# The next head pair's query projection moved into the inverse levels, the value projection into its place in the steps

## The edit

The key projection's chunks stand at passes 1, 3, ..., 15 of the inverse, and the query projection's at passes 17, 19, 20, 22, 23, 25, 26 and 28, both in pair(0). The value projection stands in the first step, where the query's was, in pair(1); the last three fill places of the steps are left empty, with small keep_busy products added in steps 2 and 3, and the second low-rank product of icl moves to pair(0). ScalarE copies the raw key and query inside the inverse; VectorE does the small vectors and the key shift there, the query shift right behind it, and the value shift ahead of the features. The pieces of the norm of the pair before (tail) run at every second pass instead of every third.

```diff
-                    FILL = (
-                        (),
-                        (lambda: low_rank(0, 1, 0), lambda: project(Q, 1, (0, 1))),
-                        (lambda: project(Q, 1, (2, 3, 4)),),
-                        (lambda: project(Q, 1, (5, 6, 7)),),
-                        (),
-                        (lambda: knorm(), lambda: low_rank(1, 0, 1)),
-                        (lambda: project(VV, 0, (0, 1)),),
-                        (lambda: project(VV, 0, (2, 3)),),
-                        (lambda: project(VV, 0, (4, 5)),),
-                        (lambda: low_rank(1, 1, 1), lambda: project(VV, 0, (6, 7))),
-                        (),
-                    )
+                    K_AT = tuple(range(1, 2 * KC, 2))
+                    Q_AT = (17, 19, 20, 22, 23, 25, 26, 28)
+                    FILL = {
+                        1: (lambda: low_rank(0, 1, 0), lambda: project(VV, 1, (0, 1))),
+                        2: (lambda: project(VV, 1, (2, 3, 4)),),
+                        3: (lambda: project(VV, 1, (5, 6, 7)),),
+                        5: (lambda: slot_read(2), lambda: knorm(), lambda: slot_read(), lambda: low_rank(1, 0, 1)),
+                        6: (lambda: slot_read(), lambda: low_rank(1, 1, 0)),
+                    }
...
                             if q == 1:
                                 pe.wait_ge(sem("yvar_read"), 1).then_inc(sem("yvar_read"), -1)
-                            if q == 2:
                                 pe.wait_ge(sem("r_copied"), 1).then_inc(sem("r_copied"), -1)
-                            if following and q == 2:
-                                take_weights()
-                            if following and q % 3 == 2 and q < 3 * KC:
-                                project(K, 0, (q // 3,))
+                                if following:
+                                    take_weights()
+                            if following and q in K_AT:
+                                project(K, 0, (K_AT.index(q),))
+                            if following and q in Q_AT:
+                                if q == Q_AT[0]:
+                                    slot_read()
+                                project(Q, 0, (Q_AT.index(q),))
...
-                            if not following or j == 1:
+                            if not following or j:
                                 keep_busy(pe, 5, 3)
...
-                            if not following or j == 1:
+                            if not following or j:
                                 keep_busy(pe, 5, 5)
...
-                            if u == 3 * KC:
-                                act.wait_ge(sem("tail_done"), 1).then_inc(sem("tail_done"), -1)
-                                if following:
-                                    copy_raw(K)
+                            if following and u == 14:
+                                copy_raw(K, 0)
+                            if following and u == 26:
+                                copy_raw(Q, 0)
...
-                            if following:
-                                if j == 1:
-                                    copy_raw(Q)
-                                if j == 3:
-                                    icl_tanh(1)
-                                    copy_raw(VV)
+                            if following and j == 1:
+                                copy_raw(VV, 1)
...
+                                if j == 2:
+                                    icl_tanh(1, 0)
...
-                            if q % 3 == 2 and q < 3 * KC:
-                                tail(q // 3, i)
+                            if q % 2 and q < 2 * KC:
+                                tail(q // 2, i)
+                            if following:
+                                if q == 2 * KC - 1:
+                                    dve.sem_inc(sem("tail_done"), 1)
+                                if q == 18:
+                                    vectors()
+                                if q == 21:
+                                    shift(K)
...
                         if following:
-                            vectors()
-                            shift(K)
+                            shift(Q)
                             decay(0)
                         advance(0)
                         if following:
                             decay(1)
                         advance(1)
                         if following:
-                            shift(Q)
                             normed_k()
                         advance(2)
                         if following:
+                            shift(VV)
+                            bonus_input()
                             features(0)
                             features(1)
-                            shift(VV)
-                            bonus_input()
+                            dve.sem_inc(sem("ahead_done"), 1)
                             queries(True)
```

More of the change, by code:

```diff
@@ L762, in _, with slot_read @@
                     HALF = ((0, HD), (HD, P))
-                    def slot_read():
-                        pe.wait_ge(sem("e_read"), 1).then_inc(sem("e_read"), -1)
+                    def slot_read(n=1):
+                        pe.wait_ge(sem("e_read"), n).then_inc(sem("e_read"), -n)
                     def project(s, q, chunks):
-                        if chunks[0] == 0 and s != K:
-                            slot_read()
                         for c in chunks:
@@ L778, in low_rank @@
                     def low_rank(s, z, q):
-                        if s:
-                            slot_read()
                         for a, b in halves:
@@ L803, in take_weights @@
                         pe.wait_ge(sem("win_in"), 64).then_inc(sem("win_in"), -64)
-                    FILL = (
-                        (),
-                        (lambda: low_rank(0, 1, 0), lambda: project(Q, 1, (0, 1))),
-                        (lambda: project(Q, 1, (2, 3, 4)),),
-                        (lambda: project(Q, 1, (5, 6, 7)),),
-                        (),
-                        (lambda: knorm(), lambda: low_rank(1, 0, 1)),
-                        (lambda: project(VV, 0, (0, 1)),),
-                        (lambda: project(VV, 0, (2, 3)),),
-                        (lambda: project(VV, 0, (4, 5)),),
-                        (lambda: low_rank(1, 1, 1), lambda: project(VV, 0, (6, 7))),
-                        (),
-                    )
+                    K_AT = tuple(range(1, 2 * KC, 2))
[7 more added lines that the diff above has]
+                    }
                     def ahead(n):
-                        for piece in FILL[n]:
+                        for piece in FILL.get(n, ()):
                             piece()
@@ L1014, in heads @@
                         if following:
-                            slot_read()
-                            slot_read()
+                            slot_read(2)
                         pe.wait_ge(sem("wg_in"), 16).then_inc(sem("wg_in"), -16)
@@ L1070, in done, with copy_raw @@
                             act.sem_inc(sem(name), 1)
-                    def copy_raw(s):
+                    def copy_raw(s, q):
                         act.wait_ge(sem("e_ready"), 1).then_inc(sem("e_ready"), -1)
-                        act.activation(raw[:, place[s]], pair(place[s]), ACT.Copy).then_inc(act_done, 1)
+                        act.activation(raw[:, place[s]], pair(q), ACT.Copy).then_inc(act_done, 1)
                         done("raw_ready", "e_read")
@@ L1084, in decay_tanh, with icl_tanh @@
                         done("e_read", "lw_ready")
-                    def icl_tanh(z):
+                    def icl_tanh(z, q=1):
                         act.wait_ge(sem("e_ready"), 1).then_inc(sem("e_ready"), -1)
@@ L1090, in icl_tanh @@
                             act.wait_ge(sem("r_shifted"), 1).then_inc(sem("r_shifted"), -1)
-                        act.activation(icl[z], pair(1), ACT.Tanh, scale=0.5, bias=hv[:, 14 + z:15 + z]).then_inc(act_done, 1)
+                        act.activation(icl[z], pair(q), ACT.Tanh, scale=0.5, bias=hv[:, 14 + z:15 + z]).then_inc(act_done, 1)
                         done("e_read", "icl_ready", *(("win_free",) if z else ()))
@@ L1214, in _ @@
                     exps(1)
-                    copy_raw(Q)
+                    copy_raw(Q, 1)
                     icl_tanh(0)
-                    copy_raw(VV)
+                    copy_raw(VV, 0)
                     icl_tanh(1)
@@ L1239, in _ @@
                             pool.wait_ge(sem("raw_ready"), 1).then_inc(sem("raw_ready"), -1)
+                            if s == K:
+                                pool.wait_ge(sem("tail_done"), 1).then_inc(sem("tail_done"), -1)
                             pool.tensor_tensor(out[:, 1:T - 1], src[:, 0:T - 2], src[:, 2:T], ALU.add).then_inc(pool_done, 1)
@@ L1339, in bonus_input @@
                         dve.sem_inc(sem("bonus_in"), 1)
-                        dve.sem_inc(sem("ahead_done"), 1)
```

(1 more changed line is left out.)

## What the kernel has to compute

```python
r, k, v, u = jnp.split(h @ ev_w_in, [D_A, 2 * D_A, 3 * D_A], axis=-1)
r = r + (centred_shift(r) - r) * mu_rkv[0]          # the same for k and v
w_pre = w0 + tanh(xw @ w1) @ w2                     # per direction
decay = exp(-exp(-softplus(-w_pre) - 0.5))
icl = sigmoid(a0 + (xa @ a1) @ a2)
kk = k * k_k / norm(k * k_k)
k_dir = k * (1 + (icl - 1) * k_a)
# scan over tokens, for each head and direction:
S = S * w_t - (S @ kk_t) (kk_t * a_t)^T + v_t k_t^T
y_t = S @ r_t
out = (groupnorm(y) + sum(r * k * r_k) * v) * gate
```

## The kernel as it stood

| | |
|---|---|
| median of 3 runs | 2588.47 us |
| profiled execution, its time | 2590.27 us |
| its span | 2588.1 us |
| TensorE busy (PE) | 2363.8 us (91%) |
| VectorE busy (DVE) | 1805.7 us (70%) |
| ScalarE busy (ACT) | 1253.2 us (48%) |
| mean granted TensorE clock | 0.969 |
| even-layer projections, L774 (18 of 8 chunks) | 181.4 us in 576 matmul instructions |
| predicated copies of the inverse, L1435 | 130.9 us in 180 |

### Its profile

One profiled execution on the slowest core, in us unless ns is written; L12 is line 12 of the kernel. 1 busy time (PEld: TensorE's weight loads), 2 busy tenths in 40 slices (PEclk: granted clock), 3 DMA queues, 4 the chain that ended last, 5 costly groups with the idle time before them and its releaser, 6 DMA issues. The chain is left out here.

```text
span 2588.1 us, 51714 instructions
## 1 busy us (share of the span) xinstructions
PE 2363.8 (91%) x19518; PEld 1582.7 (61%) x19518; DVE 1805.7 (70%) x2317; ACT 1253.2 (48%) x1545; POOL 158.0 (6%) x160
## 2 busy tenths in 40 slices
PE   5987999989999789699999999899896999999996
PEld 2435776767676665466666666555554666666665
DVE  2344675767666612799999999379417989999993
ACT  2021323232323301587878888202215877888882
POOL 1000000000000000000000000000000000000000
PEclk8998999999999999899999999999998999999998
DMA  9853010101010021799999998501007999999993
GB/s 369 331 209 115 3 31 3 31 3 32 3 32 14 9 84 49 280 380 383 388 388 383 390 386 339 185 1 66 1 13 274 376 383 383 389 388 388 385 380 92
DMA packets 176368, 539.35 MB, mean 208 GB/s; under 512 B 12417, under 2 KB 48897, under 8 KB 176066
## 3 DMA queue, kind: packets, MB, share of 16 engines
q1 hardware_dynamic: 169666, 514.63, 51.8%
q0 software_dynamic: 6528, 22.29, 3.7%
HBM read 510.29 MB, written 26.61 MB: 207 GB/s over the span
## 5 line engine op out<-in xcount | busy, mean ns | idle before, releaser
L1931 DVE TENSOR_TENSOR wl<-raw,wh 128x1024 fp32r<-128x1024 f32 x768 | 896.7, 1221 | 76.3 <-DVEq L1930 68.9
L1873 ACT ACTIVATE wh<-raw 128x1024 fp32r<-128x1024 f32 x768 | 794.7, 1057 | 233.8 <-ACTq L1872 224.8
L1806 PE MATMUL ps<-wh,xs 128*80 128x512 f32 x3072 | 843.9, 393 | 4.6 <-PEq L1801 4.6
L1806 PEld LDWEIGHTS ps<-wh,xs 128*80 128x80 f32 x3072 | 449.2, 148 | 243.1 <-issue 4.9
L1806 PE MATMUL ps<-wl,xs 128*80 128x512 f32 x1536 | 476.1, 391 | 0.0
L1806 PEld LDWEIGHTS ps<-wl,xs 128*80 128x80 f32 x1536 | 227.1, 148 | 126.9
L1435 DVE COPY_PREDICATED wk<-m,ps 128x512 f32<-128x512 uint8 x180 | 130.9, 732 | 107.0 <-DVEq L1434 106.8
L774 PE MATMUL ps<-h,wk 128*128 128x512 f32 (+1 forms) x576 | 181.4, 457 | 3.3 <-PEq L1039 3.1
L1155 ACT ACTIVATE wk<-ps 128x256 f32<-128x256 f32 (+1 forms) x180 | 66.0, 366 | 199.6 <-ACTq L1154 199.5
L774 PEld LDWEIGHTS ps<-h,wk 128*128 128x128 f32 x576 | 95.5, 195 | 81.8 <-issue 78.0
L2050 PE MATMUL ps<-h,wk 128*128 128x512 f32 (+1 forms) x448 | 124.8, 440 | 3.3 <-PEq L2041 3.3
(11 more groups left out here) (285 smaller groups left out, 2750.4 us busy)
## 6 DMA issues: line engine op xcount, KB each, us to landing
raw<-in_moe_w_gate SPq DMA_DIRECT2D x64, 2048.0 KB, 10.2
raw<-in_moe_w_up SPq DMA_DIRECT2D x64, 2048.0 KB
raw<-in_moe_w_down SPq DMA_DIRECT2D x64, 2048.0 KB, 12.5
wk<-in_mod_w SPq DMA_DIRECT2D x24, 2048.0 KB, 11.0
wk<-in_ev_w_in SPq DMA_DIRECT2D x18, 512.0 KB, 5.4
wk<-in_od_w_in SPq DMA_DIRECT2D x4, 2048.0 KB, 14.7
ysum<-raw SPq DMA_DIRECT2D x10, 512.0 KB, 16.7
hrow<-rows SPq DMA_DIRECT2D x10, 512.0 KB, 5.6
```

What stands on the lines that cost most here:

```text
L1806: last = pe.matmul(ps[0:CAP, b0 + k], lhs[:, xk, c, :], w[:, s, a:b], start=c == 0 and xk == 0 and w is wh, stop=c == KC - 1 and xk == 1)
L1873: act.activation(wh[:, n % SPLIT], raw[:, n // 4 % RAW, n % 4], ACT.Copy).then_inc(sem("high_ready"), 1)
L1931: dve.tensor_tensor(wl[:, n % SPLIT], raw[:, n // 4 % RAW, n % 4], wh[:, n % SPLIT].bitcast(F32), ALU.subtract).then_inc(sem("low_ready"), 1)
```

## Expected

TensorE was taken to bound the inverse levels, busy 40.5 of 44.3 us. Adding 9.5 us there and getting 3.5 us back gave 6 us a pair, 30 us over five: 2615 us, range 2594 to 2631.

## Timing with the edit

The kernel after takes 2628.2 us (median of 4 runs, 2626.07 to 2628.44) against 2586.65 us (2581.08 to 2593.22); the medians are 41.5 us apart. The interval lies wholly above 1, so the kernel is slower, though by less than 2%. The profiled execution has a span of 2626.3 us, 38.2 us above the 2588.1 us of before.

What follows compares the result with a forecast made beforehand.

Steps and rivals of the forecast that it cites:

- The term for the levels: Inverse levels: eight query chunks of 1.35 us add 10.8 us, partly into 3.8 us idle, so 9.5 us more a pair.
- The give-back in the steps: Steps behind the levels, from the third on: removed filler returns 2.5 to 4 us a pair, taken as 3.5.
- the third state update: Third step: without two value chunks (2.38 us) ahead of the state products, the update comes about 1.3 us earlier.
- feature product: VectorE in the steps: the GpSimd value shift no longer meets the features, where one product took 1.92 instead of 0.83 us.
- The clock: Behind the levels: denser late levels may keep the granted clock up, gaining about 3 us a pair; chance three in ten.
- The strongest opposite case: Late levels hide most query chunks in waits for ScalarE's copies, clock full behind: about 2585 us; faster 0.08, same 0.16.

## Afterwards

### Why the prediction was right, and where its terms were off

**The main cause.** The kernel became slower because TensorE limits the inverse levels and the query projection was added there. In the levels TensorE was busy for 39.8 of 43.6 us a pair; with the query chunks it is busy for 49.5 of 50.3 us (means of five pairs), at full clock both times. The five levels take 33.5 us more, of the 38.2 us that the span grew. With seven of the eight query chunks left out, and all else as after the change, the kernel took 1.0013 times the time before (0.9994 to 1.0031), where the full change takes 1.0149. In its profile 18.6 of the 33.5 us left the levels. The other 15 us stayed: about 6 us are the work of the one query chunk that was left, and the rest is idle time of TensorE. It now lies mostly in the last two levels, which the query chunks otherwise fill; two key chunks had stood there before the change and none does now. In the kernel before, seven key chunks issued twice made the five levels 22.0 us longer in the profile and the time 1.0059 times as long.

**The term for the levels: right mechanism, too large.** The prediction took 9.5 us a pair: eight chunks of 1.35 us, less a small part for idle time. The levels grew by 6.7 us. TensorE's busy time rose by 9.7 us, 1.21 us a chunk, and 3.0 us of its 3.9 us idle time were filled. The prediction had counted only 1.3 us of them as filled. Seven doubled key chunks cost 0.63 us each: 0.93 us of work each, a third of which fell into idle time.

**The give-back in the steps: the mechanism is there, its size was not paid out.** The prediction counted 3.5 us back a pair, from the third state update coming 1.3 us earlier and from a feature product at 0.83 instead of 1.92 us. These two terms add up to only 2.4 us; no row carries the rest of the 3.5. The feature product did what was said. The steps as a whole gave back 0.2 us a pair. The step that failed is that the products left over in the steps would keep their speed. TensorE idled for 1.59 us where the value chunks had stood, the granted clock fell to 0.50, the lower of its two levels (1.2 GHz), and in the second pair the product for u and the state products, which the third update waits for, took 1.9 us each instead of 1.1. With dummy products in the gaps, one pair kept the clock at 1.00 throughout. Its third update came 1.3 us earlier than in the undisturbed pairs before the change (35.4 us behind the levels instead of 36.7 to 36.8), and its steps took 56.4 us, against 58.5 to 58.9 us: 2.3 us back, about the sum of the two named terms. It is one pair of one execution. In the kernel after, the pairs whose clock did not drop right behind the levels gave back 1.2 us each, and one pair more had that drop, which costs about 3 us.

The Trainium skill, page "TensorE: Matmul & The Clock Gate", section "Part 1: The HAM clock gate", says that the rate set by this gate was seen only at full and at half, never between. The trace agrees: the slow stretches stand at 0.50 from edge to edge, and 0.61 or 0.70 are windows that hold both rates.

**The clock: the prediction looked at the wrong side.** It gave three in ten to a gain, that denser late levels would keep the clock up behind them. The drop behind the levels came in two of the five pairs before and in three after, so no gain is seen. The clock was lost in and behind stretches that the change made emptier: late in the steps of all five pairs, and in the first chunk matrices of four of them. There four masked copies and their products took 1.6 us longer (5.61 instead of 4.00 us), 6.4 us in sum, a term that the prediction did not have. In the second pair TensorE now idles 1.19 and 2.01 us ahead of them, where it idled once for 1.03 us before. Two runs show that the missing filler is the reason. In the kernel before, leaving out seven value chunks in the steps gave less work, a clock of 0.69 in the second half of the second pair's steps, and 1.0044 times the time. In the kernel after, dummy products in the gaps removed the late drops and those in the matrices from all five pairs.

**The sum.** Predicted was +9.5 - 3.5 = +6 us a pair, 30 us. In the profile it is +6.7 (levels), -0.2 (steps) and +1.3 (matrices), 7.8 us a pair, 39 us. The cost of the levels was overrated by 2.8 us and that of the rest underrated by 4.6 us. The two errors partly cancel, and that is luck: with the levels sized as predicted and the rest as measured, the estimate would be 10.6 us a pair, 53 us in all, outside the range. 2628.2 us lies near the upper end of the range of 2594 to 2631 us.

**The strongest opposite case** was that late levels hide most of the chunks in waits for ScalarE's copies and the clock stays up, at 2585 us. The levels hid 3.0 of 9.7 us a pair, and the clock did not stay up.

**What was ruled out.** VectorE's key shift inside the levels is not the main cause: with it moved back behind them the levels took 250.3 instead of 251.7 us. The clock is not the main cause: dummy products in the gaps brought the chunk matrices back to 97.2 us and the kernel to a ratio of 1.0101 (1.0062 to 1.0141), with the levels as long as without the dummies (251.1 us). The matrices and the steps together became 13.7 us shorter, about a third of the 39.1 us that the profile had grown by.

**What stays open.** With seven query chunks left out TensorE waits for 5.6 us a pair in the levels, against 3.9 us before the change, with the key shift in the levels or behind them. Of these, 4.6 to 4.8 us lie in the last two levels, where only one chunk is left; what ends each of these waits was not followed. The closer spacing of the key chunks, and ScalarE's copies of the raw projections, were not tried by themselves. Why the clock drops right behind the levels in some pairs and not in others is not shown either.

### What to carry to other kernels

Filler is cheap only where the engine waits: compare its busy time with the length of the stretch that receives it. Here the levels had 3.9 us of room a pair for 9.7 us of work. Work that stands in waits of TensorE and looks free to remove may be what keeps its clock up; ask of each stretch that is emptied what its remaining matmuls cost at half the clock, and whether these are on the path. Where a filler must go, small dummy products in the gaps can be cheaper than the gap: here the ratio to the kernel before was 1.0101 with them (1.0062 to 1.0141) and 1.0149 without (1.0128 to 1.0169). This is more work and probably less time, but the intervals overlap. Compare only stretches with the same clock: before the change a pair with the drop behind the levels had steps 3 us longer than one without, more than the whole give-back of 2.3 us that was looked for.

### What the runs showed of the hardware

Taking work from TensorE made the kernel slower. With seven value chunks left out in each of five pairs the kernel took 1.0044 times as long (1.0023 to 1.0064). In the profiled execution, the longest of ten, the steps took 322.3 instead of 299.8 us, with the granted clock at 0.50 for 20.5 of the 33 us of the second pair's second half. In the second pair of the kernel after the clock fell to 0.50 at a gap of 1.59 us of TensorE; in the kernel before the gap at that place was 0.65 us and the clock stayed at 1.00. Whether the one gap or the emptier stretch around it decides is not shown. The drop right behind the levels comes in some pairs and not in others of the same execution, which makes about 3 us in each such pair, a scatter of the kernel's own (steps of 58.5 to 58.9 us without it and 61.7 to 62.1 us with it before the change).
